# Four late-modulation units moved from the retention heads to the token units of the mix stage

**Profile.** How to read it: one execution, slowest core, us unless ns; L and a number is a source line. 1 busy time by engine, 2 the same in 40 slices (tenths; PEclk the granted TensorE clock), 3 DMA queues, 4 the chain that set the end, 5 groups by cost and what they waited for, 6 DMA issues and landing times. The chain is left out here.

```text
span 849.8 us, 7924 instructions; the slowest of 8 cores (840.1 to 849.8 us)
## 1 busy us (share of the span) xinstructions
PE 680.6 (80%) x2656; PEld 422.6 (50%) x2656; DVE 574.3 (68%) x1400; ACT 214.4 (25%) x411; POOL 215.0 (25%) x185
## 2 busy tenths in 40 slices
PE   6798999898999999999865777768676776666664
PEld 1167888787884887877552323224232322222221
DVE  1266389888885858689669575767666576655545
ACT  2365112131204521697411201102020201000001
POOL 0010443416150000000026342434333243333310
PEclk9999999999999999999987999999999999999998
DMA  8994766365547940899959999999999999999994
GB/s 258 337 316 167 229 222 237 133 211 199 208 151 236 352 147 36 256 319 345 341 181 319 342 345 339 326 341 344 341 334 329 344 343 334 332 346 339 345 331 174
DMA packets 37209, 236.36 MB, mean 278 GB/s; under 512 B 6192, under 2 KB 6576, under 8 KB 10416
## 3 DMA queue, kind: packets, MB, share of 16 engines
q0 software_dynamic: 18720, 134.23, 46.2%
q1 hardware_dynamic: 17296, 96.38, 33.1%
q10 hardware_dynamic: 1152, 5.24, 1.9%
HBM read 235.29 MB, written 0.54 MB: 278 GB/s over the span
## 5 line engine op out<-in xcount | busy, mean ns | idle before, releaser
L1829 PE MATMUL pr_acc<-pr_row,pr_diagonal 128*128 128x512 f32 x512 | 255.4, 627 | 122.4 <-DVE pr_diagonal L1766 121.5
L1615 POOL DMA_INDIRECT pr_row<-in_experts,pr_expert x126 | 139.0, 1103 | 407.2 <-PE pr_acc L1829 213.5
L1829 PEld LDWEIGHTS pr_acc<-pr_row,pr_diagonal 128*128 128x128 f32 x512 | 89.2, 193 | 284.8 <-DVE pr_diagonal L1766 218.1
L1756 DVE SCALAR_TENSOR_TENSOR pr_row<-pr_row,h 128x1024 f32<-128x1024 f32 x128 | 156.7, 1224 | 102.0 <-DMA pr_row<-in_experts,pr_expert 101.8
L1599 ACT ACTIVATE pr_acts<-pr_dots 128x1 f32<-128x1 f32 x128 | 25.9, 202 | 307.7 <-DVE pr_row L1756 307.7
L1766 DVE TENSOR_SCALAR pr_diagonal<-ident,pr_acts,pr_gates 128x128 f32<-128x128 f32 x128 | 49.5, 387 | 35.7 <-ACT pr_acts L1599 35.4
L362 DVE SCALAR_TENSOR_TENSOR conv<-padded,taps,conv 128x128 f32<-128x128 f32 x240 | 73.1, 382 | 0.0
L282 PE MATMUL at_k_bank<-h_hi,st_hi 128*128 128x512 f32 x128 | 52.2, 408 | 1.0 <-DVE st_lo L222 1.0
L284 PE MATMUL at_k_bank<-h_hi,st_lo 128*128 128x512 f32 x128 | 50.6, 395 | 0.0
L283 PE MATMUL at_k_bank<-h_lo,st_hi 128*128 128x512 f32 x128 | 50.6, 395 | 0.0
L209 ACT ACTIVATE st_hi<-st_raw 128x1024 fp32r<-128x1024 f32 x38 | 38.8, 1057 | 41.9 <-DMA st_raw<-in_w_k 30.0
(11 more groups left out here) (298 smaller groups left out, 990.7 us busy)
## 6 DMA issues: line engine op xcount, KB each, us to landing
st_raw<-in_w_mod_late SPq DMA_DIRECT2D x12, 1024.0 KB, 6.6
mod_space<-in_w_mod SPq DMA_DIRECT2D x8, 1024.0 KB, 17.6
st_raw<-in_w_glu SPq DMA_DIRECT2D x8, 1024.0 KB, 6.2
st_raw<-in_w_query SPq DMA_DIRECT2D x5, 1024.0 KB, 15.2
st_raw<-in_w_k SPq DMA_DIRECT2D x4, 1024.0 KB, 8.2
st_raw<-in_w_q SPq DMA_DIRECT2D x4, 1024.0 KB, 8.0
weights<-in_w_mod_late SPq DMA_DIRECT2D x4, 1024.0 KB, 8.6
st_raw<-in_w_g SPq DMA_DIRECT2D x4, 1024.0 KB, 6.7
```

The lines of the kernel that those rows point to most:

```text
L1615: nc.gpsimd.indirect_dma_start(rows[at % RING], None, a["experts"], bass.IndirectOffsetOnAxis(ap=expert[:, ORDER[at]:ORDER[at] + 1], axis= ...
L1756: v.scalar_tensor_tensor(out=u, in0=u, scalar=1.0, in1=h2[:], op0=ALU.mult, op1=ALU.mult, accum_out=dots[:, slot:slot + 1]).then_inc(dotte ...
L1829: nc.tensor.matmul(acc[half][:], diagonal[at % DIAGONALS][:], rows[at % RING][:, D + half * HALF:D + (half + 1) * HALF], start=(at == 0), ...
```

**Starting point.**

| | before |
|---|---|
| time, median of 3 (lowest to highest) | 848.61 us (847.98 to 850.95) |
| profiled execution | 851.63 us; span of its slowest core (core 1) 849.8 us |
| spans of the 8 cores | 840.1 to 849.8 us, granted clock 0.973 to 0.979 |
| busy in the span of core 1 | TensorE 680.6 us (80%), VectorE 574.3 (68%), ScalarE 214.4 (25%), GpSimd 215.0 (25%) |
| moved by DMA | 236.36 MB, mean 278 GB/s |

**Reference program.**

```python
mod_lat = (jax.nn.silu(c) @ w_mod[layer] + b_mod[layer])[:, None, :]
sh1, sc1, g1, sh2, sc2, g2 = jnp.split(mod_lat, N_MOD, axis=-1)
h = _modulate(_rms_norm(lat, gain[0]), sh1, sc1)
y = _mixer(h, *mixer_w, rope, st_f, st_b)            # retention heads, convolution, gates, output projection
lat = lat + g1 * _rms_norm(y, gain[1])
h = _modulate(_rms_norm(lat, gain[2]), sh2, sc2)
lat = lat + g2 * _rms_norm(_peer(h, *peer_w), gain[3])
```

**Modification.** The plan holds four late-modulation units fewer in the heads: head 1 sums units 4 and 5, head 2 units 6 and 7, head 3 units 8 to 11. In heads 1 and 2 no unit is summed any more between the turning of the first and of the second group of keys. Units 12 to 15 are loaded and summed in `mix`, one ahead of each of the token pairs 0 to 3. The last arithmetic on the late rows and their store move behind unit 15, the store behind the load of gate unit `ga` 0, together with the loads of `x_own` and `keys`. `c_row` takes the space of `lat1`, so that it lives on in `mix`; `x_own` is loaded there only after the last sum. The units summed and all arithmetic are the same. The rest of the diff passes `c_row` on.

```diff
-        order += run_of("mod", 4 * h, 4 * h + 1) + [("glu", 2 * h)] + run_of("mod", 4 * h + 2, 4 * h + 3) + [("glu", 2 * h + 1)]
+        order += run_of("mod", 2 * h + 2, 2 * h + 3) + [("glu", 2 * h)] + (run_of("mod", 10, 11) if h == HEADS - 1 else []) + [("glu", 2 * h + 1)]
...
-MIX_ORDER = (run_of("g", 0, 3) + [("x", 4)] + run_of("x", 0, 3) + run_of("v", 0, 3) + run_of("ga", 0, 3) + run_of("ret", 0, 3) + run_of("gb", 0, 3)
+MIX_ORDER = (run_of("g", 0, 3) + [("x", 4)] + [pair for n in range(4) for pair in (("mod", 12 + n), ("x", n))] + run_of("v", 0, 3) + run_of("ga", 0, 3) + run_of("ret", 0, 3) + run_of("gb", 0, 3)
              + run_of("conv", 0, 3) + [("out", n) for n in (0, 2, 1, 3)])
...
+    early = {("g", 3): ("x", 0), ("x", 4): ("x", 1), ("x", 0): ("x", 2), ("x", 1): ("x", 3), ("x", 2): None, ("x", 3): ("ga", 0),
+             ("v", 0): ("ga", 1), ("v", 1): None, ("v", 2): None, ("v", 3): None}
...
+def sum_late(nc, dve, stream, c_row, late, n):
+
+    v4, pair = divmod(n, KT // 2)
+    at = stream.index["mod", n]
+    w = stream.whole(at, 2)
+    stream.wait_loaded(dve, at)
+    for e in range(2):
+        j = 2 * pair + e
+        last = nc.vector.scalar_tensor_tensor(out=w[:, e, :], in0=w[:, e, :], scalar=1.0, in1=c_row[:], op0=ALU.mult, op1=ALU.mult,
+                                              accum_out=late[:, v4, j:j + 1])
+    last.then_inc(stream.dve_read, 1)
...
                 if h > 1:
-                    sum_mod(4 * h)
-                    sum_mod(4 * h + 1)
+                    sum_mod(2 * h + 2)
+                    sum_mod(2 * h + 3)
                 step(h, 1)
                 turn_keys(h, 0)
-                sum_mod(4 * h + 2)
-                sum_mod(4 * h + 3)
+                if h == HEADS - 1:
+                    sum_mod(10)
+                    sum_mod(11)
                 step(h, 2)
                 turn_keys(h, 1)
...
-                if n == unit["v", 0]:
+                if n == unit["ga", 0]:
                     sp.wait_ge(late_final, 1)
                     sp.dma_start(late_rows.rearrange("v n -> (v n)").rearrange(eight, v=4, p=P), late[:]).then_inc(late_stored, 16)
-                if n == unit["v", 2]:
+                if n == unit["ga", 0]:
+                    sp.wait_ge(stream.dve_read, 4 * KT // 2)
                     sp.dma_start(lat1[:], a["x_own"]).then_inc(x_loaded, 16)
                     sp.dma_start(keys[:], a["keys"]).then_inc(keys_loaded, 16)
...
                 dve.wait_ge(late_loaded, 32)
+                dve.wait_ge(stream.dve_read, 4 * KT // 2)
...
-                if (name, i) == ("g", 2):
+                if name == "mod":
+                    sum_late(nc, dve, stream, c_row, late, i)
+                if (name, i) == ("mod", 15):
                     finish_late_rows()
...
-            own = q.sb("own", [P, KT, WIN])
+            own, c_row = q.sb("own", [P, KT, WIN]), lat1
```

More of the change, by code:

```diff
@@ L254, in plan_units @@
             plan += [((name, n), a["token_pairs"][n], "tokens")]
+        elif name == "mod":
+            plan += [((name, n), a["w_mod_late"][n], "dve")]
         else:
@@ L271, in split_next @@
 def split_next(name, i, n, unit):
-    early = {("x", 3): ("ga", 0), ("v", 0): ("ga", 1), ("v", 1): None, ("v", 2): None, ("v", 3): None}
+    if name == "mod":
+        return None
+    early = {("g", 3): ("x", 0), ("x", 4): ("x", 1), ("x", 0): ("x", 2), ("x", 1): ("x", 3), ("x", 2): None, ("x", 3): ("ga", 0),
+             ("v", 0): ("ga", 1), ("v", 1): None, ("v", 2): None, ("v", 3): None}
     if (name, i) not in early:
@@ L695, in sum_mod @@
             def sum_mod(n):
[L697 to L704, removed]
+                sum_late(nc, dve, stream, c_row, late, n)
             def step(h, part):
@@ L977, in _, with mix @@
             scores(HEADS - 1)
-def mix(nc, a, stream, ident, ones, own, branch, weights, cols, late, late_rows, lat1, h2, h2_t, keys, keys_loaded):
+def mix(nc, a, stream, ident, ones, own, c_row, branch, weights, cols, late, late_rows, lat1, h2, h2_t, keys, keys_loaded):
     unit = stream.index
@@ L1460, in _ @@
                 n += base
+                if name == "mod":
+                    continue
                 if name == "x":
@@ L1842, in layer_program @@
         stored = p.sem("out_stored")
-        weights = p.sb("weights", [P, HEADS, TILES, P])
+        weights, lat1 = p.sb("weights", [P, HEADS, TILES, P]), p.sb("lat1", [P, D])
         slots = Pool(nc, keep)
@@ L1861, in layer_program @@
             h_ctx = t.sb("h_ctx", [P, KT, CTX + 1])
-            c_row = t.sb("c_row", [P, D])
             late, cols = q.sb("late", [P, 4, KT]), q.sb("cols", [P, 2, 2, KT])
@@ L1868, in layer_program @@
             stream.extend(r)
-            lat1, h2 = r.sb("lat1", [P, D]), r.sb("h2", [P, D])
+            h2 = r.sb("h2", [P, D])
             h2_t = r.sb("h2_t", [P, KT, P])
             keys, keys_loaded = r.sb("keys", [P, SIDES, N_KEYS]), r.sem("keys_loaded")
-            mix(nc, a, stream, ident[:], ones[:], own, branch, weights, cols, late, late_rows, lat1, h2, h2_t, keys, keys_loaded)
+            mix(nc, a, stream, ident[:], ones[:], own, c_row, branch, weights, cols, late, late_rows, lat1, h2, h2_t, keys, keys_loaded)
         peer(nc, a, stream, ident[:], late_rows, lat1, h2, h2_t, keys, keys_loaded, out, stored)
```

**Forecast.** The prediction took TensorE to bound the heads, except where it waits for VectorE. From 848.6 us it took 7.5 us gained in the heads and added 5.5 us lost in the mix stage: 846.6 us, range 842 to 852.

**Effect.** Change in run time: +1.1%.

The kernel became slower: 856.88 us (median of 4, 855.14 to 865.52) against 848.95 us (median of 4, 847.98 to 850.95). The two medians have the ratio 1.009; the estimate from all these executions is 1.0106, with a 95% interval of 1.0069 to 1.0144. The profiled execution took 858.27 us; its slowest core is core 6 with a span of 856.5 us, where before it was core 1 with 849.8 us.

The account below looks back on a forecast made before the run.

**Why the forecast of no change was wrong.**

The main cause of the slower time is the place that the four units took in the mix stage's stream of loads, ahead of work that others wait for: gate unit 0 landed so late that VectorE stood still for 3.2 to 5.3 us ahead of moving out the token sums, and token pair 0 landed up to 15 us after its issue, so that TensorE waited up to 5.6 us. In a typical core the stage grew by 9.6 us, while the heads gave back 4.9 us; in the slowest cores of the two profiles it was 17.5 against 9.0 us, and the time rose from 848.95 to 856.88 us. With the same loads and sums, but token pair 0 loaded first and gate unit 0 split after the token sums are moved out, the stage grew by 1.8 us only, and the kernel took 868.07 us beside 867.26 us for the kernel before on the same chip. The arithmetic of the sums is the smaller part: made on data already in SBUF, without the loads, it lengthened the stage up to value unit 0 by 4.8 us, where loads with hardly any arithmetic did so by 9.4 us.

1. *The two waits of TensorE for the turned keys in the heads vanish, and the clock drops around them, 7.5 us gained.* Right in the mechanism. Between the slowest cores the mix stage starts 9.0 us earlier (260.6 to 251.6 us), the wait for the turned keys falls from 6.1 to 1.6 us, and the clock of 0.72 around it is 1.00. But the size was read from one core. In the profile before, the slowest core had this wait two times in full; six of the other seven had it once, 2.9 us. The median core gained 4.9 us. With the four units left out altogether the cores at full clock (above 0.96 of it over the span) took 844.2 us against 849.5 us before, which confirms some 5 us. Cores whose clock in the heads was only 0.82 to 0.84 gained next to nothing (867.1 us against 867.5 us).

2. *The four units' sums mostly fit into VectorE's idle time of the mix stage, and push the moving out of the token sums by 3.4 us.* Right: with the sums made on data already in SBUF, without the loads, the moving out came 3.1 us later.

3. *A longer gap on TensorE ahead of the value units may cost a clock drop, about 1.7 us.* Right, and it was no "may": with the resident sums the first value unit ended another 1.7 us later, and after the change 2.0 us in a typical core. In the slowest core TensorE waited 9.63 us, and then the 16 matmuls of the first value unit took 6.74 us where they had taken 3.69. These are the rows from the timeline of the slowest core after, and before:

```profile
342.42 6.74 PE L1471 MATMUL mx_bank<-weights,mx_rows 128*128 128x256 f32 x16 [9.63 <-DVE mx_rows L1240]
```

```profile
337.07 3.69 PE L1456 MATMUL mx_bank<-st_raw,mx_rows 128*128 128x256 f32 x16 [1.27 <-issue]
```

   The granted clock from 340 to 350 us is 0.57 after, so most of it ran at 1.2 GHz; before, it is 1.00 from 330 to 350 us, the level of 2.4 GHz. The Trainium skill, "TensorE: Matmul & The Clock Gate", section "Part 1: The HAM clock gate", says that an array which has been idle is throttled to half rate until activity releases it. The traces agree: 0.72 around waits of 2.9 us in the heads before, 0.57 behind the wait of 9.63 us in the mix stage after.

4. *Gate unit 0 may land late, which would make the delay of the moving out up to 7 us; counted at 5.5 us for the whole stage.* This is the step that failed most widely. The late landing was treated as a chance beside a likely case, but it follows from the order of the loads: value unit 3 needs the slot of unit 14, which VectorE frees at 318.68 us, and gate unit 0 goes out behind it, at 319.15 us, and is there at 329.16 us (times of the slowest core). VectorE is done with the late rows at about 325 us and must wait, 5.26 us in that core and 3.7 us in a typical one. The stretch up to the moving out grew by 6.1 us in a typical core and 8.5 us in the slowest. Two runs show that the wait for this load sets it: with the units loaded but hardly summed VectorE waited 6.0 to 7.4 us and the stretch kept 5.2 of its 6.1 us, and with the split moved behind the moving out the stretch was back within 0.3 us. With the clock drop of 2.0 us the moving out cost 8.1 us in a typical core and 11.6 us in the slowest, where 5.5 us was counted.

5. *TensorE runs without a gap through the token pairs.* This was read from the kernel before and not asked again for the changed one; nothing was counted for it, and it failed as well. Unit 12 is loaded ahead of token pair 0 and unit 13 right behind it, so that pair 0 was there 15.0 us after its issue in the slowest core (8.0 us in the slowest before). ScalarE splits it ahead of the silu that frees a bank for pair 4, so TensorE waited 5.6 us. It cost 5.9 us in that core and 1.6 us in a typical one. With pair 0 loaded first it landed 6.1 to 7.6 us after its issue, and the stretch to the context sums took 29.1 us in all cores, as before. The Trainium skill, "DMA: Bandwidth & Descriptors", section "Queues, rings and completion order", says that each DMA engine takes the descriptors of one ring in order; by that, 1 MB in front delays the next. The trace agrees in the order, but the delay was larger than that of 1 MB in the slowest core: at the 361 GB/s of that stretch 1 MB takes 2.9 us, an estimate, and the pair came 7.0 us later than before. The run with pair 0 first also shows that this alone was no cure: its cores at full clock took 855.2 us against 849.5 us, since the wait for gate unit 0 stayed.

6. *The expert stage only starts earlier or later.* Right: from the end of the mix stage to the end of the span it is 430.2 us before and 429.0 us after.

The sum for the slowest core comes out: -9.0 (heads) + 5.9 (token pair 0) + 8.5 (sums and gate unit 0) + 3.1 (clock) = +8.5 us, where the end of its mix stage moved by 8.4 us. The spans differ by 6.7 us (849.8 to 856.5 us), since the rest was 1.8 us shorter in that core. The forecast had -7.5 + 5.5 = -2.0 us in this place. The terms of the sums and of the loads do not add, since VectorE makes sums while it would wait: the resident sums alone lengthened the stage up to value unit 0 by 4.8 us, the loads alone by 9.4 us (2.1 + 5.2 + 2.1, from the rounded medians of the stretches), both together by 9.7 us.

With the split of gate unit 0 moved alone, the whole time was 876.43 us against 872.56 us, though its cores at full clock took 845.2 against 849.5 us. Most of this is accounted for: the slowest cores ran the heads at a clock of 0.84, cores with such a clock gained next to nothing even with the units left out (867.1 us against 867.5 us), and they still waited for token pair 0, 33.9 and 34.0 us to the context sums against 29.1 us. What stays open is why such cores gain nothing in the heads, why the landing of token pair 0 spreads from 8.4 to 14.9 us over the cores, and whether gate unit 0 loaded in time but still split first would have kept the stage short; no run tried that.

**What to carry to other kernels.**

Work moved into an engine's idle time brings its loads along, and in a shared stream of slots each load delays the later ones twice: by its bytes, and by the slot that it holds until it has been used. In this kernel gate unit 0 went out 21.7 us later by the clock of the slowest core, while the stage itself had started 9.0 us earlier. So walk the new order of loads with the time at which each slot is freed, and ask of each load behind the moved ones which engine meets it first in its program, and who waits for that engine. When the metric is the slowest core, look at the waits of all cores before pricing a gain: a wait that the slowest core has twice and the others once is worth only the single one. Here the slowest core showed 9.0 us in the heads, and the median core gained 4.9 us.

**What the runs showed of the hardware.**

The same multiply-and-sum over 128x1024 takes 1.22 us in the mix stage, where GpSimd has nothing to do, and up to 3.41 us in head 1 of the kernel before, beside an addition and a product on GpSimd. The timelines of VectorE and GpSimd in core 1:

```profile
142.07 1.75 DVE L702 SCALAR_TENSOR_TENSOR st_raw<-st_raw,c_row 128x1024 f32<-128x1024 f32 x1
...
143.75 3.41 DVE L702 SCALAR_TENSOR_TENSOR st_raw<-st_raw,c_row 128x1024 f32<-128x1024 f32 x1
```

```profile
142.69 3.38 POOL L608 TENSOR_TENSOR at_decay<-at_decay,at_back 128x1024 f32<-128x1024 f32 x1
```

The Trainium skill, "GPSIMD Engine Reference", section "Specifications", says that GpSimd shares its SBUF interfaces with VectorE and that they contend when a VectorE instruction has two SBUF inputs; this one has two, and the trace agrees. So a sum in the heads could take more of VectorE's time than the plain 1.22 us: the 24 of heads 1 to 3 took 1.54 us in the median. How much of the gain in the heads this makes up was not measured. Also, at equal work a core's wait for one and the same load can differ by several us: token pair 0 landed 8.4 to 14.9 us after its issue in the 8 cores of the profile after, and the stretch that it bears on took between 29.1 and 35.0 us. And the heads can run at a mean granted clock of 0.82 to 0.84 in both cores of a pair, as in cores 0 and 1 of the run with the units left out, while cores 2 and 3 beside them have 1.00.
